# Prefix stage of a gated-linear-attention kernel: second head's key products in place of 100 unread products, gates by token chunks, main x tiles later

**Profile.** One profiled execution on the slowest core, in us unless ns is written; L12 is line 12 of the kernel. 1 busy time (PEld: TensorE's weight loads), 2 busy tenths in 40 slices (PEclk: granted clock), 3 DMA queues, 4 the chain that ended last, 5 costly groups with the idle time before them and its releaser, 6 DMA issues.

```text
span 1274.0 us, 23743 instructions; the slowest of 8 cores (1266.7 to 1274.0 us)
## 1 busy us (share of the span) xinstructions
PE 1215.5 (95%) x8550; PEld 658.0 (52%) x8550; DVE 579.5 (45%) x975; ACT 560.1 (44%) x1143; POOL 96.1 (8%) x130
## 2 busy tenths in 40 slices
PE   2799999999999999999999999999999999999995
PEld 2555666554454446445544454556655555554442
DVE  4454543125513542462256555532256555666227
ACT  6464532326614641663164334422146464766222
POOL 0000010000100100010001211100000000000001
PEclk9989999999999999999999999999999999999998
DMA  9959476233944284455448898646544545435868
GB/s 257 191 107 192 102 115 128 39 55 74 182 67 67 91 156 67 67 151 87 62 99 190 188 197 192 148 73 122 73 61 67 94 67 94 67 61 130 152 135 301
DMA packets 110776, 151.89 MB, mean 119 GB/s; under 512 B 5448, under 2 KB 84872, under 8 KB 108440
## 3 DMA queue, kind: packets, MB, share of 16 engines
q0 software_dynamic: 84016, 88.65, 43.4%
q1 hardware_dynamic: 26360, 61.60, 16.7%
q10 hardware_dynamic: 288, 0.14, 0.0%
HBM read 193.58 MB, written 29.10 MB: 175 GB/s over the span
## 4 chain that ended last, share of the span: by engine, by line
PE 90%; DMA 4%; ACT 3%; issue 2%; DVE 1%; DVEq 0%; SPq 0%; POOL 0%; ACTq 0%; POOLq 0%
PE ps L346 28%; PE ps L707 17%; PE ps L522 9%; PE ps L651 7%; PE ps L441 4%; PE ps L409 3%; ACT arena L802 2%; DMA sb_wbuf<-w_in_a 2%; DMA arena<-xw 2%; PE ps L359 2%; PE ps L453 2%; PE ps L347 2%; PE ps L671 2%; PE ps L747 1%; PE ps L720 1%
## 5 line engine op out<-in xcount | busy, mean ns | idle before, releaser
L1130 DVE TENSOR_TENSOR arena<-ps,arena 128x512 f32<-128x512 f32 (+8 forms) x344 | 194.6, 569 | 463.5 <-PE ps L523 151.1
L346 PE MATMUL ps<-sb_wbuf,arena 128*128 128x512 bf16 (+1 forms) x1710 | 388.1, 379 | 0.0
L802 ACT ACTIVATE arena<-arena 128x512 bf16<-128x512 f32 (+9 forms) x363 | 263.8, 750 | 275.1 <-DVE arena L1130 203.4
L802 ACT ACTIVATE arena<-ps 128x512 bf16<-128x512 f32 (+9 forms) x343 | 176.4, 553 | 327.7 <-PE ps L347 102.0
L346 PEld LDWEIGHTS ps<-sb_wbuf,arena 128*128 128x128 bf16 (+1 forms) x1710 | 163.4, 98 | 196.0 <-issue 7.3
L707 PE MATMUL ps<-arena,sb_wbuf 128*128 128x384 bf16 (+1 forms) x1440 | 230.0, 313 | 0.0
L707 PEld LDWEIGHTS ps<-arena,sb_wbuf 128*128 128x128 bf16 x1440 | 138.4, 98 | 82.9 <-issue 11.9
L522 PE MATMUL ps<-arena,sb_wbuf 128*128 128x384 bf16 (+1 forms) x720 | 128.1, 330 | 0.0
L1130 DVE TENSOR_TENSOR arena<-ps,sb_gvec 128x512 bf16<-128x512 bf16 (+4 forms) x142 | 105.0, 777 | 48.0 <-PE ps L360 30.8
L1130 DVE TENSOR_TENSOR arena<-arena 128x1024 bf16<-128x1024 bf16 (+3 forms) x120 | 72.9, 613 | 59.0 <-ACT arena L802 54.2
L651 PE MATMUL ps<-sb_wbuf,arena 128*128 128x512 bf16 x432 | 99.2, 379 | 0.1
(11 more groups left out here) (118 smaller groups left out, 849.6 us busy)
## 6 DMA issues: line engine op xcount, KB each, us to landing
sb_wbuf<-w_in_a POOLq DMA_DIRECT2D x26, 1024.0 KB, 15.6
arena<-xw SPq DMA_DIRECT2D x16, 1024.0 KB, 10.5
sb_wbuf<-w_in_b POOLq DMA_DIRECT2D x16, 1024.0 KB, 14.0
arena<-xw SPq DMA_DIRECT2D x36, 256.0 KB, 7.7
sb_wbuf<-w_in_a POOLq DMA_DIRECT2D x16, 512.0 KB, 20.9
arena<-st_in SPq DMA_DIRECT2D x16, 512.0 KB, 12.8
ssamp<-arena SPq DMA_DIRECT2D x16, 512.0 KB, 3.5
sb_wbuf<-w_out_a POOLq DMA_DIRECT2D x8, 1024.0 KB, 17.6
```

Of the source, the lines that this page charges most:

```text
L346: e.matmul(psum[b][:T, 0:nco], lhsT=xTt[:, k, c0:c0 + T], rhs=wt[:, k, wc:wc + nco], start=k == 0, stop=False)
L802: return e.activation(out=out, in_=in_, func=func, **kw)
L1130: return e.tensor_tensor(out=out, in0=in0, in1=in1, op=op)
```

**Timings so far.**

| what | value |
|---|---|
| median of 3 runs (lowest to highest) | 1273.39 us (1271.76 to 1273.68) |
| profiled execution: span, slowest core | 1274.0 us |
| spans of the 8 cores | 1266.7 to 1274.0 us |
| TensorE matmul busy | 1215.5 us (95%) |
| VectorE / ScalarE busy | 579.5 us (45%) / 560.1 us (44%) |
| chain that ended last, TensorE's share | 90% |
| TensorE busy, 54 to 64 us | 6.07 of 10.00 us |
| TensorE busy, 64 to 100 us | 35.08 of 36.00 us |

**Reference program.**

```python
xn = rmsnorm(h, g_norm)
q, k, v, r, glow = split(xn @ w_in, ...)
logg = log_sigmoid(glow @ w_gate_up + b_gate) / 16
# state after the prefix, one head (decay from token s to the end of the prefix)
S = einsum('sd,se->de', k * exp(b_last - b), v)      # b = cumsum(logg)
```

**Patch.** TensorE: the 100 unread products go. The gate products of the first head are given per token chunk, so the first chunk's two (one per half of the channels) come before the second chunk is there. The second head's gates and keys follow the first head's keys at once; PKN of the first head stands inside them; the third head's gates come before the first PM. PM of the first head takes its banks in another order (`PMB`). The first main x tile is transposed in the middle of the first PM, the second after it, and each later head transposes tiles 3h-1, 3h and 3h+1 in place of 3h, 3h+1 and 3h+2. ScalarE and VectorE follow: PEL of the first head no longer stands behind the first main tile's SQM, and SQM(0) stands behind PEL(1). VectorE's `pkd` is called per chunk. The load of the first value weights waits for the second half of the first key weights in place of the last prefix tile.

```diff
+        PMB = ((0, 1, 4, 5), (4, 5, 0, 1), (4, 5, 0, 1), (4, 5, 0, 1))
...
                     GLOW("m", n // 3 - 1, xT)
 
 
+            def PLGC(h, dc, c):
+                c0, n = PCHUNKS[c]
+                b = take(6 + c, "plg", h, dc, c)
+                if h == 0 and dc == 0:
+                    e.wait_ge(*at("glow", "p", c))
+                e.matmul(psum[b][:, 0:n], lhsT=wgu[:, HP[h] * 256 + dc * 128:HP[h] * 256 + (dc + 1) * 128], rhs=glowTp[0:16, c0:c0 + n],
+                         start=True, stop=True).then_inc(*done("plg", h, dc, c))
+                freed[b] = ("pnle", h, dc, c)
+
             def PLG(h, dcs=(0, 1)):
                 for dc in dcs:
-                    for c, (c0, n) in enumerate(PCHUNKS):
-                        b = take(6 + c, "plg", h, dc, c)
-                        if h == 0 and dc == 0:
-                            e.wait_ge(*at("glow", "p", c))
-                        e.matmul(psum[b][:, 0:n], lhsT=wgu[:, HP[h] * 256 + dc * 128:HP[h] * 256 + (dc + 1) * 128], rhs=glowTp[0:16, c0:c0 + n],
-                                 start=True, stop=True).then_inc(*done("plg", h, dc, c))
-                        freed[b] = ("pnle", h, dc, c)
+                    for c in range(2):
+                        PLGC(h, dc, c)
 
             def PKTP(h, c, k0, k1):
                 c0, n = PCHUNKS[c]
...
-            def PM(h):
-                for q in range(8):
-                    b = take((4, 5, 0, 1)[q % 4], "pm", h, q)
+            def PM(h, q0=0, q1=8):
+                for q in range(q0, q1):
+                    b = take(PMB[h][q % 4], "pm", h, q)
...
-                    b = take(4 + dc, "ps", h, dc)
+                    b = take(PMB[h][dc], "ps", h, dc)
...
             e.wait_ge(*at("wk0", "k", 0))
             PKTP(0, 0, 0, 8)
             XTR("p", 6, 128, xbp[6])
+            e.wait_ge(*at("wgu",))
+            PLGC(0, 0, 0)
             GLOW("p", 1, xTp)
             PKTP(0, 1, 0, 8)
-            e.wait_ge(*at("wgu",))
-            PLG(0, (0,))
+            PLGC(0, 1, 0)
+            PLGC(0, 0, 1)
             e.wait_ge(*at("wk1", "k", 0))
             PKTP(0, 0, 8, 16)
-            PLG(0, (1,))
+            PLGC(0, 1, 1)
             PKTP(0, 1, 8, 16)
-
-            take(7, "warm")
-            for _ in range(100):
-                e.matmul(psum[7][:, 0:128], lhsT=ident[:, :], rhs=ident[:, :], start=True, stop=True)
-            for h in range(4):
+            PLG(1, (0,))
+            PKTP(1, 0, 0, 8)
+            PKTP(1, 0, 8, 16)
+            PLG(1, (1,))
+            PKTP(1, 1, 0, 8)
+            PKN(0)
+            PKTP(1, 1, 8, 16)
+            PLG(2)
+            PM(0, 0, 4)
+            XU(0)
+            PM(0, 4, 8)
+            XU(1)
+            PS(0)
+            for h in range(1, 4):
                 PKN(h)
-                if h == 0:
-                    PLG(1, (0,))
-                XU(3 * h)
-                if h == 0:
-                    PLG(1, (1,))
+                XU(3 * h - 1)
                 if h < 3:
                     PKT(h + 1)
-                if h < 2:
-                    PLG(h + 2)
+                if h == 1:
+                    PLG(3)
+                XU(3 * h)
+                PM(h)
                 XU(3 * h + 1)
-                PM(h)
-                XU(3 * h + 2)
                 PS(h)
             for h in range(4):
                 values(h)
...
                     ins = act(out[0:16, t * 128:t * 128 + T], psum[6 + c % 2][32 * j:32 * j + 16, 0:T], AF.Copy)
                 ins.then_inc(*done("glow", ph, c))
 
-            def glow_m(n):
-                if n in (2, 5, 9):
-                    glow("m", n // 3, glowT) if n < 9 else glow("m", 2, glowT)
+            def PEE(h, dc, c):
+                c0, n = PCHUNKS[c]
+                e.wait_ge(*at("plg", h, dc, c))
+                if h and c == 0:
+                    e.wait_ge(*at("pcum", h - 1, dc))
+                act(gqp[:, dc, c0:c0 + n], psum[6 + c][:, 0:n], AF.Exp, scale=-1.0, bias=nbn[:, 2 * HP[h] + dc:2 * HP[h] + dc + 1]).then_inc(*done("pnle", h, dc, c))
+
+            def PELN(h, dc):
+                e.wait_ge(*at("pnle", h, dc, 1))
+                act(gqp[:, dc, :], gqp[:, dc, :], AF.Ln, bias=1.0).then_inc(*done("pnl", h, dc))
 
             def PE_(h):
                 for dc in range(2):
-                    for c, (c0, n) in enumerate(PCHUNKS):
-                        e.wait_ge(*at("plg", h, dc, c))
-                        if h and c == 0:
-                            e.wait_ge(*at("pcum", h - 1, dc))
-                        act(gqp[:, dc, c0:c0 + n], psum[6 + c][:, 0:n], AF.Exp, scale=-1.0, bias=nbn[:, 2 * HP[h] + dc:2 * HP[h] + dc + 1]).then_inc(*done("pnle", h, dc, c))
-                    e.wait_ge(*at("pnle", h, dc, 1))
-                    act(gqp[:, dc, :], gqp[:, dc, :], AF.Ln, bias=1.0).then_inc(*done("pnl", h, dc))
+                    PEE(h, dc, 0)
+                    PEE(h, dc, 1)
+                    PELN(h, dc)
 
             def PEL(h):
                 for dc in range(2):
...
-                    act(Sf[:, HP[h], dc, :], psum[4 + dc][:, :], AF.Copy).then_inc(*done("Sp", h, dc))
+                    act(Sf[:, HP[h], dc, :], psum[BANK["ps", h, dc]][:, :], AF.Copy).then_inc(*done("Sp", h, dc))
...
             for t in range(7):
                 SQ("p", t, 128, xf[t], xbp[t], ss0, rs0)
             glow("p", 0, glowTp)
+            e.wait_ge(*at("nbn",))
+            PEE(0, 0, 0)
+            PEE(0, 1, 0)
             glow("p", 1, glowTp)
-            e.wait_ge(*at("nbn",))
-            PE_(0)
+            PEE(0, 0, 1)
+            PELN(0, 0)
+            PEE(0, 1, 1)
+            PELN(0, 1)
+            PEL(0)
+            PE_(1)
+            PKN(0)
+            PEL(1)
             SQM(0)
-            PEL(0)
-            for h in range(4):
+            PE_(2)
+            SQM(1)
+            PEL(2)
+            SQM(2)
+            PS(0)
+            for h in range(1, 4):
                 PKN(h)
-                if h == 0:
-                    PE_(1)
+                SQM(3 * h)
+                if h == 1:
+                    PE_(3)
                 SQM(3 * h + 1)
-                if h == 0:
-                    PEL(1)
-                glow_m(3 * h - 1)
-                if h < 2:
-                    PE_(h + 2)
+                if h == 1:
+                    glow("m", 0, glowT)
+                    PEL(3)
+                elif h == 2:
+                    glow("m", 1, glowT)
                 SQM(3 * h + 2)
-                glow_m(3 * h)
-                if h < 2:
-                    PEL(h + 2)
-                SQM(3 * h + 3)
-                glow_m(3 * h + 1)
+                if h == 3:
+                    glow("m", 2, glowT)
                 PS(h)
             for h in range(4):
                 values(h)
...
                 e.tensor_tensor_scan(out=gkp[:, dc, :], data0=one1[:, 0:1].broadcast_to([128, 896]), data1=gqp[:, dc, :], initial=0.0,
                                      op0=ALU.mult, op1=ALU.add).then_inc(*done("pcum", h, dc))
 
-            def pkd(h):
-                for c, (c0, n) in enumerate(PCHUNKS):
-                    for dc in range(2):
-                        e.wait_ge(*at("pkt", h, c, dc))
-                        e.wait_ge(*at("pel", h, dc))
-                        tt(kdTp[:, dc, c0:c0 + n], psum[BANK["pkt", h, c, dc]][:, 0:n], gkp[:, dc, c0:c0 + n], ALU.mult).then_inc(*done("pkd", h, c, dc))
+            def pkd(h, c):
+                c0, n = PCHUNKS[c]
+                for dc in range(2):
+                    e.wait_ge(*at("pkt", h, c, dc))
+                    e.wait_ge(*at("pel", h, dc))
+                    if h and c == 0 and dc == 0:
+                        e.wait_ge(*at("pkn", h - 1, 1))
+                    tt(kdTp[:, dc, c0:c0 + n], psum[BANK["pkt", h, c, dc]][:, 0:n], gkp[:, dc, c0:c0 + n], ALU.mult).then_inc(*done("pkd", h, c, dc))
 
             def MTe(h, q):
                 e.wait_ge(*at("pm", h, q))
...
             XT("p", 6, 128, xTp)
             pscan(0, 0)
             pscan(0, 1)
+            pkd(0, 0)
+            pkd(0, 1)
+            pscan(1, 0)
+            pscan(1, 1)
+            pkd(1, 0)
             scale_m(0)
-            pkd(0)
-            for h in range(4):
+            pkd(1, 1)
+            for q in range(4):
+                MTe(0, q)
+            XT_m(0)
+            pscan(2, 0)
+            MTe(0, 4)
+            MTe(0, 5)
+            pscan(2, 1)
+            MTe(0, 6)
+            MTe(0, 7)
+            XT_m(1)
+            scale_m(2)
+            for h in range(1, 4):
+                XT_m(3 * h - 1)
+                scale_m(3 * h)
+                if h < 3:
+                    pkd(h + 1, 0)
+                    pkd(h + 1, 1)
                 XT_m(3 * h)
-                if h == 0:
-                    pscan(1, 0)
-                    pscan(1, 1)
-                scale_m(3 * h + 1)
-                if h < 3:
-                    pkd(h + 1)
+                for q in range(8):
```

(13 more changed lines are left out.)

**After the run.** Change in run time: +0.69%.

The changed kernel takes 1282.13 us (median of 4 runs, 1281.81 to 1282.54), the kernel before 1273.54 us beside it (4 runs): ratio 1.0069, 95% interval 1.0057 to 1.0081. It is slower by 8.6 us, where faster by 6 us was forecast. In the later comparisons some executions take several per cent longer, with a lower granted clock on one die; they count in the medians but not in the ratios.

The account below looks back on a forecast made before the run. The chain was taken as 90% TensorE, with nothing behind limited by loads. 9.7 - 1.5 - 4 leaves about 4 us, the clock adds about 2, together about 6 us: 1267 us, range 1262 to 1271.5 us.

Parts of the forecast that it names:

- The stretch behind the first head's keys (the hole: unread products and a wait) is worth 9.7 us: TensorE, 54.20 to 63.88 us: 5.75 us of unread products and the wait behind them lose 9.7 us.
- ScalarE's last exponentials of the first head stood behind the first main tile: ScalarE before PKN: 3.90 us waiting for the tile, some 2.4 us sum and root, then the exponentials, 2.55 us.
- 1 to 2 us of idling ahead of the second head's keys: TensorE can't start the second head's keys until the first bank has been read: 1 to 2 us of idling.
- A new wait of some 4 us at the third head's gates: At about 70 us TensorE stands some 4 us for a bank that ScalarE frees late.
- The gate products split by chunks save some tenths: First head's gate products, given per chunk, take some tenths off the chain of decays.
- The slow clock behind the hole covers less of the work, 2 us won: The slower clock (0.84) of 64 to 100 us covers less work when TensorE is held up less: about 2 us.
- The waits of about 1 us behind PKN in the later heads stay: Later heads: x tile's transposes wait about 1 us right after PKN for ScalarE to read its banks; this stays.
- It should come through to the end: The gain of about 6 us reaches the kernel's end: chain 90% TensorE, nothing behind it limited by loads.
- The other side: slow clock to 120 us and late weights, 1276 us: Clock 0.84 lasts to 120 us, second head's value or third head's key weights land late: 1276 us; slower had 0.04.

**Why the prediction was wrong.**

The main cause of the slowdown is a place that the prediction did not look at: the last head. The change moves every main tile's transposes, so that in each later head one tile is transposed ahead of the key products and one behind them. The last head has no key products (they belong to the next head), and there the transposes of tiles 8 and 9 stand back to back. Both go through one buffer for the normalised tile, so ScalarE can start on tile 9 only when TensorE has done with tile 8: TensorE stands 5.03 us, and x^T k behind it takes 14.89 us in place of 12.40 us since the clock fell in that wait (core 4 against core 3 of the kernel before). With the last tile's transposes alone moved into the middle of that x^T k, the kernel took 1274.28 us in place of 1282.13 us: 7.8 of the 8.6 us, or 7.4 us if the ratios to the kernel before are compared. With the wait kept but filled with 90 unread products, x^T k took 12.40 us and the kernel 1277.63 us, so the slow stretch is the clock's and not the loads'.

Point by point:

- *The stretch behind the first head's keys (the hole: unread products and a wait) is worth 9.7 us.* Wrong in size for the kernel. That was the reading of core 5, the slowest; there ScalarE stood 3.90 us for the first main tile's load. On five of eight cores the hole was 5.6 us, no longer than the unread products. The kernel's time is that of the slowest core, but all eight lie within 7.3 us (1266.7 to 1274.0 us), so what only core 5 can gain is soon no longer what counts.
- *ScalarE's last exponentials of the first head stood behind the first main tile.* Right, and the wait ahead of PKN (the turning round of the first head's keys) is gone.
- *1 to 2 us of idling ahead of the second head's keys.* Right: 1.39 us.
- *A new wait of some 4 us at the third head's gates.* Right: 4.11 us, though from 74.8 us on and not from about 70 us. ScalarE frees the bank only behind the second head's last exponentials and the first tile. What was left out is its price behind it: on core 4 the first half of x^T k took 8.77 us where the second half took 6.28 us. With the last tile moved and that wait filled with 75 unread products it took 6.27 us, and the kernel 0.21% less than with the last tile moved alone.
- *The gate products split by chunks save some tenths.* Wrong by the trace: TensorE waits 1.75 us there on every core, and on core 5 the 16 key products behind took 5.31 us in place of 3.63 us. ScalarE's list has the exponential of the second gate product ahead of reading the second chunk of GLOW (the rank-16 product). TensorE gives that gate product only behind the second chunk's keys, and then needs what ScalarE has not yet read. Over the eight cores the first head's keys ended at 57.5 us on average, before at 55.8 us. No run undid this step alone.
- *The slow clock behind the hole covers less of the work, 2 us won.* Wrong on most cores. The 0.84 from 64 to 100 us was core 5's; on cores 0 and 3 it was 1.00 there, so nothing was to be won back. The unread products had held it: with them taken out of the kernel before and nothing put in, all eight cores had the slow clock, the second head's keys took 13.94 us against 12.3 us, and the kernel took 1276.42 us, 3.6 us (0.28%) more. In the changed kernel useful work stands in their place, but on most cores the clock fell in the waits of 1.75 and 4.11 us.
- *The waits of about 1 us behind PKN in the later heads stay.* Right: 0.97 us. But the sum has no other term for the later heads, and this is the step that failed: what the new order of the tiles costs there stood at nothing, without a look at the last head, and it was 5.03 us of waiting and some 2.5 us of slow clock.
- *It should come through to the end.* The main part did take nearly the same time as before (924.1 and 923.7 us on core 0, from first value product to last query or gate product), so whatever the prefix wins or loses comes through.
- *The other side: slow clock to 120 us and late weights, 1276 us.* The sign was that of the result, the mechanism not: behind 60 us no wait for a load stands in the prefix, and on core 4 the clock was back at 1.00 from 86 us on, until the last head.

The milestones of core 3 show the sum. The kernel after has, by the end of the first PS (the state product) and still by the last PKN, one main tile less behind it; that tile's 1.1 us of transposes fall into its last stretch.

| core 3, us | first head's keys end | first head's PS ends | last head's PKN starts | main part starts |
|---|---|---|---|---|
| before | 55.6 | 100.7 | 177.3 | 201.2 |
| after | 57.8 | 102.6 | 179.5 | 211.2 |

Where the hole was, next to nothing is won or lost (45.1 and 44.8 us from the first to the second column): 5.6 us of hole, 1.6 us of short waits and the tile's 1.1 us went, and 1.4 + 4.1 us of waits and 2.8 us of slow clock came. The last head takes 7.8 us more (23.9 and 31.7 us): 4.0 us more of waiting, 2.7 us of slow clock and the tile.

Core 5, on which the prediction was built, gained what was forecast there and lost it again. The stretch from the end of its first head's keys to the end of the first PS fell from 53.3 to 44.4 us (with one tile's transposes less in it), and the heads between took 1.3 us less. But that stretch began 3.3 us later, and the last head took 31.5 us in place of 23.9 us, so that its main part began at 210.4 us in place of 209.7 us.

With the last tile moved, and with ScalarE's exponentials and VectorE's bank reads both put ahead of the first tile, the ratio to the kernel before was 0.9980 (0.9968 to 0.9991): the filled hole pays, a little, once the last head's wait is gone and the one at the gates is down from 4.11 to 1.58 us.

The Trainium skill, "TensorE: Matmul & The Clock Gate", Part 1, puts the rule behind this as "the default state is throttled, and activity releases the throttle". This case agrees: behind the 4.11 us wait the granted clock was 0.50 (1.2 GHz) up to 84 us and 1.00 (2.4 GHz) from 86 us on, and with the 5 us wait of the last head filled it was 1.00 throughout.

**What to carry to other kernels.**

When a loop's steps are shifted against each other, write out the first and the last round: the work that hides a producer may belong to the next round, and the last has none. A wait of TensorE costs its length and then, here, up to 2.8 us more of slow matmuls behind it. Moving an item in one engine's list only moves the wait if another engine's list holds the same late item ahead of a bank read: with ScalarE's list alone changed the kernel gained nothing (ratio 1.0019), with VectorE's changed too it came to 0.9980. Read the hole to be filled on all cores, since the page shows the slowest, and that core may be slow because its hole is longer.

**What the runs showed of the hardware.**

- How much a wait lowers the clock varies between cores: behind the same 4.11 us wait, the first half of x^T k took 8.7 to 9.1 us on seven cores of the changed kernel and 7.6 us on core 7; behind a wait of only 1.6 us (ScalarE's and VectorE's lists both changed) it took 7.94 us on six cores and 6.27 us on cores 0 and 3. Behind the 4.11 us wait the clock was at 0.50 from the first products on (core 4), and the second half, without a wait ahead, took 6.28 us on every core.
- Products of the identity that nobody reads, 57.5 ns each, held the clock at 1.00 through a wait of 5 us in the last head, as real work did.
- Two copies of one schedule on two cores of the kernel before differed by 4.1 us in the hole (5.6 and 9.7 us). On the one with the long hole ScalarE stood 3.90 us for a load; the other reached the hole 2.3 us later and did not wait for it.
